# Moving one 4-byte constant beside the epsilons, so that the tiles behind it start 32 bytes earlier

## The chip, the cores and the metric

The kernel runs on one core of a Trainium2 chip, in one launch. The metric is the device time of that core in microseconds (us), the median of several runs. The core has a matrix engine (TensorE, "PE" in the profile; its weight loads are listed apart as "PEld"), a vector engine (VectorE, "DVE"), a scalar engine (ScalarE, "ACT"), a general engine (GpSimd, "POOL") and an engine that here only issues transfers (SyncE, "SP"). All of them share one on-chip memory, SBUF, with 128 partitions. 16 DMA engines move data between SBUF and the device's main memory.

## The reference, cut to what matters

A decoder trunk of two layers on 512 tokens of width 1,024, all in float32:

```python
for layer in range(2):
    xn = rmsnorm(h, norm_mix_g[layer])
    if layer < 1:
        h = h + rwkv7_time_mix(xn, ...)             # recurrence over the tokens, 16 heads of 64
    else:
        h = h + dilated_attention(xn, k_sh, v_sh, w_q, w_o)
    h = h + hier_moe(rmsnorm(h, norm_ffn_g[layer]), ...)   # 16 experts, 2 for each token
    if layer == 0:
        kv = rmsnorm(h, kv_norm_g) @ w_kv           # keys and values that layer 1 reads
return rmsnorm(h, final_norm_g)

# in hier_moe, for each expert e:
hdn = silu(t @ w_gate[e]) * (t @ w_up[e])           # 1024 -> 512
y = y + gate[:, e:e + 1] * (hdn @ w_down[e])        # 512 -> 1024
```

## The kernel before, in words

The work runs in five stages, one after another: the projections of the recurrence (the scope "project"), its chunks of 64 tokens ("chunks"), the experts of layer 0 ("moe0"), the attention ("attn") and the experts of layer 1 ("moe1"). Each stage is a scope with tiles of its own. All engines run programs written out by hand, with semaphores between them; nothing is reordered by a scheduler.

**Where tiles stand.** A tile takes a stretch of bytes that is the same in every partition. Tiles are laid one behind another in the order in which the scopes ask for them, each stretch rounded up to 32 bytes; a scope that ends gives its stretch back. The outermost scope, in `build`, has the constants (identity matrix, masks, epsilons, small helper vectors) and the residual stream `h`. Whatever a stage allocates starts behind its last tile, `quarters`. So the starts in all five stages depend on the sizes of the small constants. One of these is `tokpart`: a single float for each partition, the partition's own number. GpSimd writes it once, and reads it twice in each layer of experts, where the lists of tokens are made (the product that writes the second half of `mtok`).

**Exact products in passes.** Weights and activations of the big products are split in two parts, `hi` (rounded to TensorE's faster float32 format, float32r) and `lo` (the rest), and each product is three passes: hi by hi, hi by lo, lo by hi. In the experts this is `product` (L1452, L1453, L1454); in the project stage it is L365 to L367, in the attention L2451 to L2453. All of these matmuls have 128 rows, 128 columns of the operand that stays and 512 columns of the one that streams, and each has a weight load of its own. In the project stage and in the attention either operand can be the one that streams.

**The experts.** Each expert has six pieces of weights (gate, up and down, two halves of each), of 1,024 KB each; a round is the work on one expert's tokens, at most 128 of them. A piece is loaded as rows of 512 floats:

```python
def load_piece(sp, m, n, slot, kind, e, half):
    sp.wait_ge(m["split_ok"], n + 1)
    ...
    sp.dma_start(raw[slot % 6][:, :].rearrange("p (k n) -> p k n", k=4),
                 w.rearrange("a (k p) n -> p (a k) n", p=P)).then_inc(m["raw_in"][slot % 6], 16)
...
nc.scalar.activation(whi[slot % SPLITS][:, :], raw[slot % 6][:, :], ACT.Copy).then_inc(m["hi_ok"], 1)
...
nc.vector.tensor_tensor(wlo[slot % SPLITS][:, :], raw[slot % 6][:, :], whi[slot % SPLITS][:, :].bitcast(fp32), ALU.subtract).then_inc(m["split_ok"], 1)
```

There are six buffers `raw`. The load of piece n waits for the split of piece n minus 6 (L1435), ScalarE writes `whi` (L1441), VectorE writes `wlo` (L1445, in some places in two halves, L1859), and TensorE runs 12 matmuls on a piece. A round is thus 72 such matmuls, and before them the token rows `xg` (fetched from main memory by an indirect DMA) and between them the hidden values `hid` are turned by transposes (L1464: 16 short ones; L1473: 8). A row `L1464 ... x16` in the timeline marks the start of a round's first transposes. Outputs `yo` go to main memory by another indirect DMA.

The starts of the tiles that the change moves, as the program lays them out, modulo 256 bytes: the six tiles of the recurrence (`rw_r`, `rw_k`, `rw_w`, `rw_a`, `rw_n`, `rw_e1`) and `xT` at 32; in "project" the splits of x and of the weights (`xhi`, `xlo`, `whi`, `wlo`) and the tiles of "chunks" at 64, since `xT` has rows of 513 floats; in "moe0" and "moe1" all big tiles (`raw`, `whi`, `wlo`, `xg`, `xhi`, `xlo`, `hid`, `hhi`, `hlo`, `yo`) at 32; in "attn" the weights (`xhat`, `whi`, `wlo`), the keys, queries and values at 32, and the splits of x and of the attention's output (`xhi`, `xlo`, `oh`, `ol`) at 0. Not moved are `ident` and `par` (128) and `h`, `late`, the masks and `ident2` (160).

Of the kernel before, what the change touches and what calls it, by code (L numbers as in the profile page):

```python
# [5 lines left out]
i32 = mybir.dt.int32  # L6
# [5 lines left out]
P = 128  # L12
T = 512
D = 1024
J = T // P
KT = D // P
HD = 64
H = D // HD
LORA = 64
GLORA = 160  # L20
C = 64
# [2573 lines left out]
def build(nc, io, out):  # L2595
    top = Scope(nc, "all")
    with top:
        g = {
            "ident": top.sb("ident", [P, P]), "par": top.sb("par", [P, P]), "eps": top.sb("eps", [P, 2]),
            "blockones": top.sb("blockones", [P, P]), "chmask": top.sb("chmask", [P, P]), "upper": top.sb("upper", [P, P]), "late": top.sb("late", [P, 4 * P]), "h": top.sb("h", [P, J, D]),  # L2600
            "ident2": top.sb("ident2", [P, C]), "down4": top.sb("down4", [P, 4]), "base16": top.sb("base16", [P, 16]), "tokrow": top.sb("tokrow", [P, J]), "tokpart": top.sb("tokpart", [P, 1]), "ints": top.sb("ints", [P, P], i32), "lowmask": top.sb("lowmask", [P, C]), "bonus": top.sb("bonus", [P, J, H]), "ss": top.sb("ss", [P, J]),
            "gain": top.sb("gain", [P, D]), "br": top.sb("br", [P, 20]), "quarters": top.sb("quarters", [P, 20]),
            "moe_in": top.sem("moe_in"),
            "bank": [top.ps(f"bank{i}", [P, 512]) for i in range(8)],
            "ready": top.sem("constants_ready"),
        }
        g["wr"] = g["late"][:, 0:2 * P].rearrange("p (k n) -> p k n", k=KT)
        g["iota"], g["ones"] = g["late"][:, 2 * P:3 * P], g["late"][:, 3 * P:4 * P]
        io["g_dram"] = nc.dram_tensor("g_dram", [T, D], fp32).ap()
        for i in range(2):  # L2610
            io[f"xn_dram{i}"] = nc.dram_tensor(f"xn_dram{i}", [T, D], fp32).ap()
        io["out_dram"] = nc.dram_tensor("out_dram", [16 * T, D], fp32).ap()
        io["y_dram"] = nc.dram_tensor("y_dram", [T, D], fp32).ap()
        io["v_dram"] = nc.dram_tensor("v_dram", [T, D], fp32).ap()
        with nc.Block() as block:
            @block.gpsimd
            def _(pool):
                ch = Chain(pool, g["ready"])
                ch.inc(nc.gpsimd.memset(g["eps"][:, 0:1], NORM_EPS))
                ch.inc(nc.gpsimd.memset(g["eps"][:, 1:2], GN_EPS))  # L2620
                ch.link(nc.gpsimd.memset(g["ident"][:, :], 0.0))
                nc.gpsimd.affine_select(out=g["ident"][:, :], in_=g["ident"][:, :], compare_op=ALU.not_equal, fill=1.0, base=0,
                                        pattern=[[-1, P]], channel_multiplier=1)

        with Scope(nc, "rwkv") as s:
            rw = {n: s.sb("rw_" + n, [P, KT, T]) for n in ["r", "k", "w", "a", "n", "e1"]}
            rw["xT"] = s.sb("rw_xT", [P, KT, T + 1])
            rw["e2"] = rw["xT"][:, :, 0:T]
            rwkv_project(nc, io, g, rw)
            rw["tmp"] = s.sb("rw_tmp", [P, KT, T])  # L2630
            rwkv_chunks(nc, io, g, rw)
        if _STAGE >= 2:
            moe(nc, io, g, 0)
        if _STAGE >= 3:
            attention(nc, io, g)
        if _STAGE >= 4:
            moe(nc, io, g, 1, out)
            return
        with Scope(nc, "end") as s:
            dump = s.sem("dump")  # L2640
            with nc.Block() as block:
                @block.sync
                def _(sp):
                    sp.dma_start(out[0].rearrange("(j p) d -> p j d", p=P), g["h"][:, :, :]).then_inc(dump, 16)
                    sp.wait_ge(dump, 16)
# [26 lines left out]
```

## Time and profile before

| | |
|---|---|
| Median of 3 runs (lowest to highest) | 1548.17 us (1544.48 to 1556.44) |
| The profiled execution: its time, and the span from the first to the last instruction | 1548.11 us, 1546.3 us |
| Busy share of the span | PE 89%, PEld 69%, DVE 66%, ACT 55%, POOL 25% |
| Mean granted clock of TensorE | 0.951 |
| Moved by DMA | 301.88 MB, of these 192 loads of 1,024 KB for the experts |

The span is one execution under the profiler. Rough borders of the stages in it: project to 230 us, chunks to 520, moe0 to 870, attention to 1190, moe1 to the end. Busy shares are means over stages with different limits.

### The profile page before, as it was taken

The page shows a single profiled execution, that of the slowest core. Times are in us where ns is not written, and L with a number is a line of the kernel's source. Part 1 is how long each engine was busy: PE and PEld are TensorE (multiplying, and loading weights), DVE is VectorE, ACT ScalarE, POOL GpSimd, SP SyncE. Part 2 cuts the span into 40 slices and gives each one's busy share as a digit, 9 for nine tenths or more (in the row PEclk, how much of TensorE's full clock was granted, in tenths as well). Part 3 has the DMA queues.
Part 4 walks back from the last instruction along what each step waited for, and adds up shares of the span by engine and source line. Part 5 has one row for each costly group of instructions (what it writes and reads, how often), then busy time and mean ns, then how long its engine had stood idle before and what let it go on. Part 6 is the DMA issues. An engine that isn't in the chain of part 4 may idle for free. (4 is left out here: it accounts for less than half of the span.)

```text
span 1546.3 us, 29670 instructions
## 1 busy us (share of the span) xinstructions
PE 1374.0 (89%) x11603; PEld 1063.9 (69%) x11603; DVE 1022.1 (66%) x1351; ACT 843.8 (55%) x1263; POOL 392.4 (25%) x419
## 2 busy tenths in 40 slices
PE   3999996776769889999998699999989899999994
PEld 2277586666754477887777487878777677877772
DVE  4637652446644489988887734675454799888886
ACT  5536451434431258877776433544552488777772
POOL 1012063444650003333333200002110122223322
PEclk8999897989999999999999899999988899999997
DMA  5042300053352489999996432121101899999984
GB/s 165 8 163 82 135 2 15 10 149 99 112 173 103 163 290 373 374 369 365 369 367 242 159 117 82 55 83 55 55 28 66 284 363 378 370 373 367 365 312 170
DMA packets 172057, 301.88 MB, mean 195 GB/s; under 512 B 34589, under 2 KB 44957, under 8 KB 171952
## 3 DMA queue, kind: packets, MB, share of 16 engines
q1 hardware_dynamic: 159664, 271.59, 50.5%
q0 software_dynamic: 11232, 24.61, 4.5%
q10 hardware_dynamic: 1056, 4.19, 0.7%
q8 instruction: 76, 1.25, 0.4%
q14 instruction: 29, 0.24, 0.0%
HBM read 279.96 MB, written 34.60 MB: 203 GB/s over the span
## 5 line engine op out<-in xcount | busy, mean ns | idle before, releaser
L1441 ACT ACTIVATE moe_whi<-moe_raw 128x2048 fp32r<-128x2048 f32 x192 | 367.3, 1919 | 81.0 <-DMA moe_raw<-in_moe_w_up_dram 37.8
L1445 DVE TENSOR_TENSOR moe_wlo<-moe_raw,moe_whi 128x2048 fp32r<-128x2048 f32 x162 | 370.1, 2287 | 60.8 <-ACT moe_whi L1441 56.2
L1452 PE MATMUL all_bank<-moe_whi,moe_xhi 128*128 128x512 f32 x512 | 208.9, 408 | 4.1 <-DVE moe_xlo L1501 4.1
L1454 PE MATMUL all_bank<-moe_whi,moe_xlo 128*128 128x512 f32 x512 | 201.1, 393 | 0.0
L1453 PE MATMUL all_bank<-moe_wlo,moe_xhi 128*128 128x512 f32 x512 | 200.7, 392 | 0.0
L1452 PEld LDWEIGHTS all_bank<-moe_whi,moe_xhi 128*128 128x128 f32 x512 | 96.8, 189 | 28.7 <-DVE moe_xlo L1501 4.4
L1454 PEld LDWEIGHTS all_bank<-moe_whi,moe_xlo 128*128 128x128 f32 x512 | 96.8, 189 | 21.2
L1453 PEld LDWEIGHTS all_bank<-moe_wlo,moe_xhi 128*128 128x128 f32 x512 | 97.1, 190 | 18.4
L1452 PE MATMUL all_bank<-moe_whi,moe_hhi 128*128 128x512 f32 x256 | 102.7, 401 | 7.5 <-DVE moe_hlo L1525 4.1
L1622 POOL COPY moe_idxcol<-moe_idx 128x1 int32 (+1 forms) x30 | 28.2, 939 | 312.5 <-PE all_bank L1464 312.5
L1453 PE MATMUL all_bank<-moe_wlo,moe_hhi 128*128 128x512 f32 x256 | 100.9, 394 | 0.0
L1454 PE MATMUL all_bank<-moe_whi,moe_hlo 128*128 128x512 f32 x256 | 100.9, 394 | 0.0
L2129 DVE SCALAR_TENSOR_TENSOR attn_wlo<-attn_xhat,all_par,attn_whi 128x512 fp32r<-128x512 f32 x64 | 43.8, 747 | 80.2 <-ACT attn_whi L2112 80.2
L900 ACT ACTIVATE chunks_pw<-all_bank 128x256 f32<-128x256 f32 x144 | 48.4, 387 | 65.2 <-PE all_bank L1241 42.3
L2451 PE MATMUL all_bank<-attn_xhi,attn_whi 128*128 128x512 f32 x192 | 77.8, 405 | 1.7 <-DVE attn_wlo L2123 1.0
L2453 PE MATMUL all_bank<-attn_xhi,attn_wlo 128*128 128x512 f32 x192 | 75.9, 395 | 0.0
L2452 PE MATMUL all_bank<-attn_xlo,attn_whi 128*128 128x512 f32 x192 | 75.9, 395 | 0.0
L1859 DVE TENSOR_TENSOR moe_wlo<-moe_raw,moe_whi 128x1024 fp32r<-128x1024 f32 x60 | 72.8, 1214 | 0.0
L1025 DVE TENSOR_TENSOR chunks_pw<-all_bank,chunks_pw 64x256 f32<-64x256 f32 x64 | 27.0, 422 | 68.3 <-PE all_bank L1249 66.9
L1540 POOL DMA_INDIRECT out_dram<-moe_yo,moe_outcol x30 | 51.8, 1728 | 54.5 <-ACT moe_yo L1533 29.3
L1452 PEld LDWEIGHTS all_bank<-moe_whi,moe_hhi 128*128 128x128 f32 x256 | 48.9, 191 | 23.7 <-issue 13.9
L1625 POOL DMA_INDIRECT moe_xg<-xn_dram,moe_idxcol x30 | 56.6, 1886 | 25.5 <-POOL moe_idxcol L1622 25.5
(442 smaller groups left out, 2997.2 us busy)
## 6 DMA issues: line engine op xcount, KB each, us to landing
moe_raw<-in_moe_w_gate_dram SPq DMA_DIRECT2D x64, 1024.0 KB, 13.4
moe_raw<-in_moe_w_up_dram SPq DMA_DIRECT2D x64, 1024.0 KB, 14.0
moe_raw<-in_moe_w_down_dram SPq DMA_DIRECT2D x64, 1024.0 KB, 12.6
attn_xhat<-in_w_kv_dram SPq DMA_DIRECT2D x10, 1024.0 KB, 5.2
out_dram<-all_gain SPq DMA_DIRECT2D x16, 512.0 KB, 3.7
attn_xhat<-in_attn_w_q_dram SPq DMA_DIRECT2D x6, 1024.0 KB, 5.0
all_h<-in_rwkv_w_k_dram SPq DMA_DIRECT2D x4, 1024.0 KB, 8.1
all_h<-in_rwkv_w_v_dram SPq DMA_DIRECT2D x4, 1024.0 KB, 5.1
```

Source lines behind the costliest of these rows:

```text
L900: inc(nc.scalar.activation(dst, src, ACT.Copy), name)
L1441: nc.scalar.activation(whi[slot % SPLITS][:, :], raw[slot % 6][:, :], ACT.Copy).then_inc(m["hi_ok"], 1)
L1445: nc.vector.tensor_tensor(wlo[slot % SPLITS][:, :], raw[slot % 6][:, :], whi[slot % SPLITS][:, :].bitcast(fp32), ALU.subtract).then_inc(m[ ...
L1452: nc.tensor.matmul(bank[b][:, :], hi[:, k0 + k, :], wh[:, k, :], start=begin and k == 0, stop=False)
L1453: nc.tensor.matmul(bank[b][:, :], hi[:, k0 + k, :], wl[:, k, :], start=False, stop=False)
L1454: ins = nc.tensor.matmul(bank[b][:, :], lo[:, k0 + k, :], wh[:, k, :], start=False, stop=end and k == 3)
L1540: pool.indirect_dma_start(out_dram, bass.IndirectOffsetOnAxis(ap=outcol[:, :], axis=0), yo[:, :], None, bounds_check=NE * T - 1, oob_is_er ...
L1625: pool.indirect_dma_start(xg[:, :], None, xn_dram, bass.IndirectOffsetOnAxis(ap=idxcol[:, :], axis=0), bounds_check=T - 1, oob_is_err=Fals ...
L1859: ins = nc.vector.tensor_tensor(wlo[slot % SPLITS][:, cols], raw[slot % 6][:, cols], whi[slot % SPLITS][:, cols].bitcast(fp32), ALU.subtract)
L2451: nc.tensor.matmul(out, a[0], b[0], start=begin, stop=False)
L2452: nc.tensor.matmul(out, a[0], b[1], start=False, stop=False)
L2453: return nc.tensor.matmul(out, a[1], b[0], start=False, stop=end)
```

## The change

`eps` gets a third column, and `tokpart` becomes a view of that column; the tile `tokpart` is gone. `eps` had two floats in a stretch of 32 bytes and has three in the same stretch, so what stands between `eps` and `tokrow` stays where it is. All that stood behind `tokpart` starts 32 bytes lower: `ints`, `lowmask`, `bonus`, `ss`, `gain`, `br`, `quarters`, and the tiles of all five stages. Every engine's program has the same instructions in the same order; only addresses differ.

```diff
-            "ident": top.sb("ident", [P, P]), "par": top.sb("par", [P, P]), "eps": top.sb("eps", [P, 2]),
+            "ident": top.sb("ident", [P, P]), "par": top.sb("par", [P, P]), "eps": top.sb("eps", [P, 3]),
...
-            ... "tokrow": top.sb("tokrow", [P, J]), "tokpart": top.sb("tokpart", [P, 1]), "ints": top.sb("ints", [P, P], i32), ...
+            ... "tokrow": top.sb("tokrow", [P, J]), "ints": top.sb("ints", [P, P], i32), ...
...
+        g["tokpart"] = g["eps"][:, 2:3]
```

Starts modulo 256 bytes, before and after:

| tiles | before | after |
|---|---|---|
| `rw_r` to `rw_e1`, `xT` | 32 | 0 |
| project: `xhi`, `xlo`, `whi`, `wlo`; the tiles of chunks | 64 | 32 |
| moe0, moe1: `raw`, `whi`, `wlo`, `xg`, `xhi`, `xlo`, `hid`, `hhi`, `hlo`, `yo` | 32 | 0 |
| attn: `xhat`, `whi`, `wlo`, keys, queries, values | 32 | 0 |
| attn: `xhi`, `xlo`, `oh`, `ol` | 0 | 224 |
| `ident`, `par` (not moved) | 128 | 128 |
| `h`, `late`, masks (not moved) | 160 | 160 |

Between two tiles of one stage the distance is the same before and after.

## Rows read from the trace of the kernel before

**Rows 1.** Windows of the two expert stages: busy us by engine, clock, DMA.

```profile
core 0: us, PE busy (x) PEld busy (x) DVE busy (x) ACT busy (x) POOL busy (x), PEclk, DMA share, GB/s
640.00:700.00 60.00, 60.00 (x324) 47.92 (x323) 54.00 (x42) 48.12 (x43) 16.41 (x13) 1.00 1.02 371
1300.00:1370.00 70.00, 70.00 (x381) 55.95 (x379) 62.12 (x48) 56.02 (x51) 21.35 (x16) 1.00 1.03 372
1420.00:1480.00 60.00, 58.77 (x309) 45.52 (x306) 52.30 (x41) 46.12 (x43) 18.79 (x12) 1.00 1.03 365
```

**Rows 2.** Chain that ended last, in moe1: start us, length us, what.

```profile
1342.29 13.47 DMA moe_raw<-in_moe_w_gate_dram
1355.87 1.93 ACT moe_whi L1441
1357.82 2.30 DVE moe_wlo L1445
1360.30 14.02 DMA moe_raw<-in_moe_w_gate_dram
```

**Rows 3.** Timeline of PE: start us, us, what; where rounds begin in moe0.

```profile
580.43 0.71 PE L1464 MATMUL all_bank<-all_ident,moe_xg 64*128 64x64 f32 x16
...
722.99 0.71 PE L1464 MATMUL all_bank<-all_ident,moe_xg 64*128 64x64 f32 x16
...
816.02 0.71 PE L1464 MATMUL all_bank<-all_ident,moe_xg 64*128 64x64 f32 x16
```

**Rows 4.** The same in moe1.

```profile
1249.43 0.71 PE L1464 MATMUL all_bank<-all_ident,moe_xg 64*128 64x64 f32 x16
...
1320.71 0.71 PE L1464 MATMUL all_bank<-all_ident,moe_xg 64*128 64x64 f32 x16
1321.35 0.50 PE L1452 MATMUL all_bank<-moe_whi,moe_xhi 128*128 128x512 f32 x1
...
1338.53 0.71 PE L1464 MATMUL all_bank<-all_ident,moe_xg 64*128 64x64 f32 x16
...
1374.17 0.71 PE L1464 MATMUL all_bank<-all_ident,moe_xg 64*128 64x64 f32 x16
...
1484.53 0.71 PE L1464 MATMUL all_bank<-all_ident,moe_xg 64*128 64x64 f32 x16
```

**Rows 5.** Whom ACT waited for, 1374 to 1485 us: us in total, times, longest.

```profile
ACT moe_whi L1441 <- DMA moe_raw<-in_moe_w_up_dram: 14.9, 11, 1.5
ACT moe_whi L1441 <- DMA moe_raw<-in_moe_w_down_dram: 5.8, 12, 0.8
```

**Rows 6.** Timeline of PE, project stage: products in an unbroken run.

```profile
120.11 0.39 PE L365 MATMUL all_bank<-project_xhi,project_whi 128*128 128x512 f32 x1
...
122.83 0.39 PE L365 MATMUL all_bank<-project_xhi,project_whi 128*128 128x512 f32 x1
```

**Rows 7.** Timeline of PE, moe1: products in an unbroken run.

```profile
1333.00 0.39 PE L1452 MATMUL all_bank<-moe_whi,moe_hhi 128*128 128x512 f32 x1
...
1337.08 0.39 PE L1452 MATMUL all_bank<-moe_whi,moe_hhi 128*128 128x512 f32 x1
```

**Rows 8.** Timeline of PE, attention: products in an unbroken run.

```profile
930.09 0.40 PE L2452 MATMUL all_bank<-attn_wlo,attn_xhi 128*128 128x512 f32 x1
...
932.43 0.40 PE L2453 MATMUL all_bank<-attn_whi,attn_xlo 128*128 128x512 f32 x1
```

**Rows 9.** DMA issues of the page: KB each, median us from issue to landing.

```profile
rwkv_rw_w<-in_rwkv_w_o_dram SPq DMA_DIRECT2D x2, 512.0 KB, 5.3
rwkv_rw_xT<-in_rwkv_w_o_dram SPq DMA_DIRECT2D x2, 512.0 KB, 4.4
rwkv_rw_n<-in_rwkv_w_o_dram SPq DMA_DIRECT2D x2, 512.0 KB, 6.1
rwkv_rw_a<-in_rwkv_w_o_dram SPq DMA_DIRECT2D x2, 512.0 KB, 4.9
```

**Rows 10.** One line of the program each: count, duration ns min/median/max, first and last start.

```profile
L237 DVE TENSOR_TENSOR project_wlo<-all_h,project_whi x12: 2218/2293/3307, 49.3 to 218.7; 128x2048 fp32r<-128x2048 f32 x12
...
L1445 DVE TENSOR_TENSOR moe_wlo<-moe_raw,moe_whi x162: 2274/2291/2347, 548.4 to 1513.0; 128x2048 fp32r<-128x2048 f32 x162
```

More of the change, by code:

```diff
@@ L2598, in build @@
         g = {
-            "ident": top.sb("ident", [P, P]), "par": top.sb("par", [P, P]), "eps": top.sb("eps", [P, 2]),
+            "ident": top.sb("ident", [P, P]), "par": top.sb("par", [P, P]), "eps": top.sb("eps", [P, 3]),
             "blockones": top.sb("blockones", [P, P]), "chmask": top.sb("chmask", [P, P]), "upper": top.sb("upper", [P, P]), "late": top.sb("late", [P, 4 * P]), "h": top.sb("h", [P, J, D]),
-            "ident2": top.sb("ident2", [P, C]), "down4": top.sb("down4", [P, 4]), "base16": top.sb("base16", [P, 16]), "tokrow": top.sb("tokrow", [P, J]), "tokpart": top.sb("tokpart", [P, 1]), "ints": top.sb("ints", [P, P], i32), "lowmask": top.sb("lowmask", [P, C]), "bonus": top.sb("bonus", [P, J, H]), "ss": top.sb("ss", [P, J]),
+            "ident2": top.sb("ident2", [P, C]), "down4": top.sb("down4", [P, 4]), "base16": top.sb("base16", [P, 16]), "tokrow": top.sb("tokrow", [P, J]), "ints": top.sb("ints", [P, P], i32), "lowmask": top.sb("lowmask", [P, C]), "bonus": top.sb("bonus", [P, J, H]), "ss": top.sb("ss", [P, J]),
             "gain": top.sb("gain", [P, D]), "br": top.sb("br", [P, 20]), "quarters": top.sb("quarters", [P, 20]),
```

## The prediction

> **What bounds the kernel now.** The change moves addresses and nothing else, so I looked for the places where a transfer or an instruction that became a little shorter or longer would move the end. I read the windows first. In the two stages of the experts, the largest part of the time, TensorE is busy in all of 640 to 700 us and of 1300 to 1370 us at a granted clock of 1.00, while the 16 DMA engines are as full as they can be: share 1.02 and 1.03, 371 and 372 GB/s [rows 1]. Two engines are at their limit together, so it must be seen which one sets the pace. The chain that ended last goes through the loads in the late part of moe1: a load of 13.5 to 14.0 us, the split by ScalarE of 1.93 us, the split by VectorE of 2.30 us, and the next load into the same buffer [rows 2]. That chain alone would make one believe that transfers are everything.
>
> The starts of rounds tell it better. From 1320.71 to 1338.53 us is a round of 17.82 us [rows 4], and it is the same number all the way from 1249.43 to 1374.17 us: 124.74 us are 7 rounds of 17.82. In moe0 the 8 rounds from 580.43 to 722.99 us take 142.56 us, 17.82 each [rows 3]. So steady a number is that of an engine which never waits: TensorE runs at its own pace there, on pieces that were loaded ahead. After that the lead is used up. The 5 rounds from 722.99 to 816.02 us take 93.03 us, 18.61 each, and the 6 rounds from 1374.17 to 1484.53 us take 110.36 us, 18.39 each [rows 3, 4]; there ScalarE waits for weights to land, 14.9 us for up and 5.8 us for down [rows 5], and TensorE is 58.77 of 60 us busy [rows 1]. The DMA engines are full all along; they are only a little slower than TensorE, and it takes some 7 to 8 rounds until that shows.
>
> What a faster part can give back is small for that reason. If transfers cost nothing, the late rounds fall to 17.82: 93.03 - 5 x 17.82 = 3.93 us in moe0 and 110.36 - 6 x 17.82 = 3.44 us in moe1, 7.4 us together. If TensorE alone were faster, the DMA engines, already at their limit, would set the pace from the start, and nothing is won in the experts.
>
> **The change part by part.** *The copy of the constant.* GpSimd writes it into `eps` instead of a tile of its own, and reads it there. The instructions are the same ones in the same places, a column of one float either way: 0.
>
> *Products.* The matmuls of the experts have both operands at 32 modulo 256, and go to 0. What one costs is the distance between two starts in an unbroken run (the rows' own 0.39 us overlaps with the next). 18 steps from 1333.00 to 1337.08 us are 4.08 us, 0.2267 us each [rows 7]. In the project stage, where both operands stand at 64, 12 steps from 120.11 to 122.83 us are 2.72 us, 0.2267 us each [rows 6]. So the step from 64 to 32 is free, and since the project's tiles make just that step, they change nothing: 0. In the attention the same form of matmul takes longer: 10 steps from 930.09 to 932.43 us are 2.34 us, 0.234 us each, 3% more [rows 8]. There the weights stand at 32 and the split x at 0. The trace has two readings for it. Either what counts is how the two operands stand to each other: equal in the two quick stages, 32 bytes apart in the slow one. Or an operand at a multiple of 256 is itself the slow one. By the first reading nothing changes anywhere, for within a stage the distance stays: 0 and 0 in the experts, 0 and 224 in the attention, again 32 apart. By the second the experts' matmuls get slower (a rival, below). I take the first: the slow step is the same whichever of the two streams, and placing both operands alike gave one and the same time in the two places that the trace has. The nearest row is 0.2267, so the value is 0.
>
> *Transposes.* `ident` stays and `xg` moves, so the two, 32 apart modulo 64 before, stand alike after. 16 transposes take 0.64 us until the next product [rows 4]; with the 8 of `hid` a round has 24. If each lost or gained as much as the attention's matmul differs, 0.007 us, that would be 24 x 0.007 = 0.17 us a round, 5 us over 32 rounds. These are plain float32 and no row of that kind shows a cost of place, so I take 0, with 5 us to either side as bounds.
>
> *Splits.* VectorE's split reads and writes tiles at 160 and 64 in the project stage in 2293 ns (median) and tiles at 32 in the experts in 2291 ns [rows 10]. Place does not show: 0.
>
> *Transfers.* The rows of 2,048 bytes that make up a piece land at 0 instead of 32 modulo 256. No transfer of the trace lands at 0, so the cost has to be bounded. The nearest rows are the loads of the recurrence's output weights: the loads into `xT`, whose rows of 513 floats put each next row 4 bytes further from the grid, land in 4.4 us, those into `rw_w`, `rw_n` and `rw_a` at 32 modulo 256 in 5.3, 6.1 and 4.9 us [rows 9]. The worst placed is the quickest, so neighbours on the queue matter there and place does not. I take 0 for it. The other end is that place does matter at 256 and the loads get at least 4% faster; then the 7.4 us above are all that TensorE leaves to win. A loss would need a reason, and an address on a coarser grid gives none, so that end is 0.
>
> The Trainium skill has a rule here, in "DMA: Bandwidth & Descriptors", section "How a descriptor splits into AXI transactions": a transfer's descriptor is cut at multiples of 256 bytes, and one that starts off that grid fetches from the boundary below and pays for the unused bytes in beats of 32 bytes. It is stated for reads; if it held for the landing side too, a row of 2,048 bytes would go from 65 beats to 64, an estimate of 1.5% from that page. By that the late rounds would be 18.3 instead of 18.6 us, and the sum would be some 4 to 7 us instead of 0. The loads into `xT` do not bear it out, though no row here starts at a multiple of 256.
>
> The sum is 0: the span stays at 1546.3 us, the execution at 1548.11 us, which is within 0.1 us of the median of 1548.17 us, so the median stays at 1548.
>
> **The rivals.** *Quicker transfers.* Against it stand the four loads above; for it the share of 1.03, at which any saving counts. It shows only in the late rounds, up to 7.4 us: 1548.2 - 7.4 = 1540.8 us.
>
> *Multiples of 256 slow the matmul.* For it: the one place where an operand stands there has 0.234 instead of 0.2267 us [rows 6 to 8]. Against it: the same figure follows from the distance between the operands. If one operand cost 0.007 us and two cost 0.0133 us, a matmul of the experts would take 0.240 us and a round 17.82 + 72 x 0.0133 = 18.78 us. From 580.43 to 816.02 us 13 rounds now take 18.12 us each, from 1249.43 to 1484.53 us 18.08 [rows 3, 4]. TensorE would be the bound in all of them: (18.78 - 18.10) x 26 = 18 us, and 2 to 3 us more in the first rounds, which are at TensorE's pace now: about 1568 us. It decides from where a round of TensorE exceeds those 18.10 us, that is from (18.10 - 17.82) / 72 = 0.004 us a matmul. With 0.007 us it is a round of 18.3 us and 5 to 7 us, about 1554 us.
>
> *Both limits give way.* For more than 1% the mean round must fall by 15.5 / 32 = 0.48 us, which takes a matmul quicker by 0.003 us or more and transfers quicker by some 4% at once: about 1532 us. Nothing in the rows speaks for both.
>
> *The change does not do what it says.* Not all tiles come to multiples of 256: the split x of the attention leaves one (0 to 224), and the project's tiles go from 64 to 32. If only the absolute place of the attention's x were what made it slow, its products would gain 0.007 us each; they take no more than the stage's 320 us (870 to 1190), and 3% of that is 9.6 us at most: 1539 us.
>
> **How the numbers follow.** No change: 0.74. Quicker transfers, up to 7.4 us: 0.09. The gain in the attention: 0.04. A matmul slower by 0.007 us, still within 1%: 0.04. Slower by over 1%: 0.05. Both limits: 0.04. A measurement of this kernel can tell about 1% from no change, 15.5 us; the runs of before alone lie 12 us apart. Cases within 1% add up to 0.91; a part of it goes to both sides for what no row shows: faster 0.06, same 0.87, slower 0.07. The range takes in the two gains of 7 to 10 us, 1538, and the highest run of before with the milder slow case above, 1557.
>
> **What would show it.** In the profile after, a round at TensorE's own pace should again be 17.82 us, and a matmul 0.2267 us in the experts and 0.234 us in the attention. If the second has come down to 0.227, place counted by itself; if the first has gone up, multiples of 256 cost. The late rounds of the experts should again be 18.4 to 18.6 us at a DMA share of 1.03; 17.8 to 18.2 there would be quicker transfers. I would be wrong if any of these moved by more than 1%, or if an engine showed another duration for a tile that only changed its place.

## The result, and the profile after

| | before | after |
|---|---|---|
| Median of 10 runs each (lowest to highest) | 1548.14 us (1541.65 to 1556.44) | 1533.81 us (1529.46 to 1540.2) |
| Ratio, with its 95% interval | | 0.9907 [0.9886, 0.9928] |
| The profiled execution: time, span | 1548.11 us, 1546.3 us | 1533.26 us, 1531.5 us |
| Mean granted clock of TensorE | 0.951 | 0.949 |

The change made the kernel 0.93% faster. That is just under the 1% that was called no change, but the interval leaves 1 well outside, and the time lies below the forecast range of 1538 to 1557 us. The two profiled spans differ by 14.8 us, as the medians do (14.3 us), at the same clock.

The windows of the expert stages after, with the columns of [rows 1]; the last window ends at 1470 us, because the stage now ends earlier:

```profile
core 0: us, PE busy (x) PEld busy (x) DVE busy (x) ACT busy (x) POOL busy (x), PEclk, DMA share, GB/s
640.00:700.00 60.00, 60.00 (x324) 47.90 (x323) 54.80 (x43) 48.66 (x45) 16.65 (x13) 1.00 1.03 377
1300.00:1370.00 70.00, 70.00 (x380) 55.97 (x379) 63.08 (x49) 57.12 (x53) 19.93 (x17) 1.00 1.03 379
1420.00:1470.00 50.00, 50.00 (x262) 40.13 (x261) 45.23 (x36) 40.87 (x37) 16.79 (x13) 1.00 1.02 378
```

The DMA share is what it was, 1.02 to 1.03. What went up is what the engines moved in that time: 371 to 377, 372 to 379, 365 to 378 GB/s. In the late window TensorE is now busy in all of it.

The round starts after, which answer to [rows 3] and [rows 4], with the last product of each stage (timeline of PE: start us, length us, what). In the last of a stage's 16 rounds other transposes stand where the rounds before have those of L1464, the four of L1994. So the last mark of L1464 is not the start of the last round, and one full round lies between it and L1994:

```profile
579.27 0.71 PE L1464 MATMUL all_bank<-all_ident,moe_xg 64*128 64x64 f32 x16
...
811.01 0.71 PE L1464 MATMUL all_bank<-all_ident,moe_xg 64*128 64x64 f32 x16
...
828.89 0.66 PE L1994 MATMUL all_bank<-all_ident,moe_xg 128*128 128x128 f32 x4
...
843.00 0.39 PE L1454 MATMUL all_bank<-moe_whi,moe_hlo 128*128 128x512 f32 x1
...
1241.08 0.71 PE L1464 MATMUL all_bank<-all_ident,moe_xg 64*128 64x64 f32 x16
...
1472.83 0.71 PE L1464 MATMUL all_bank<-all_ident,moe_xg 64*128 64x64 f32 x16
...
1504.80 0.39 PE L1454 MATMUL all_bank<-moe_whi,moe_hlo 128*128 128x512 f32 x1
```

The row of L1994 in moe0 and the last product of each stage before, from the same view:

```profile
835.99 0.66 PE L1994 MATMUL all_bank<-all_ident,moe_xg 128*128 128x128 f32 x4 [1.42 <-DVE moe_xg L1874]
...
851.58 0.39 PE L1454 MATMUL all_bank<-moe_whi,moe_hlo 128*128 128x512 f32 x1
...
1520.10 0.39 PE L1454 MATMUL all_bank<-moe_whi,moe_hlo 128*128 128x512 f32 x1
```

The 13 rounds of moe0 from 579.27 to 811.01 us take 231.74 us, those of moe1 from 1241.08 to 1472.83 us 231.75 us: 17.83 us each, early and late. The lead of the loads is no longer used up.

Whom ScalarE waited for in the last six rounds, 1366 to 1473 us (columns of [rows 5]):

```profile
ACT moe_hhi L1520 <- PE all_bank L1473: 7.2, 6, 1.2
ACT moe_whi L1441 <- PE all_bank L1454: 4.8, 6, 0.8
ACT moe_yo L1533 <- PE all_bank L1454: 4.1, 13, 0.3
ACT moe_sg L1508 <- PE all_bank L1454: 3.0, 6, 0.5
```

The waits for weights to land, 14.9 and 5.8 us before, are gone; ScalarE waits for TensorE now. The page's list of DMA issues says the same (KB each, median us from issue to landing); before, the three expert loads took 13.4, 14.0 and 12.6 us, the two of the attention 5.2 and 5.0:

```profile
moe_raw<-in_moe_w_gate_dram SPq DMA_DIRECT2D x64, 1024.0 KB, 9.7
moe_raw<-in_moe_w_up_dram SPq DMA_DIRECT2D x64, 1024.0 KB, 10.3
moe_raw<-in_moe_w_down_dram SPq DMA_DIRECT2D x64, 1024.0 KB, 8.7
attn_xhat<-in_w_kv_dram SPq DMA_DIRECT2D x10, 1024.0 KB, 5.1
...
attn_xhat<-in_attn_w_q_dram SPq DMA_DIRECT2D x6, 1024.0 KB, 4.9
```

The loads of the attention moved from 32 to 0 modulo 256 too, and take what they took: their queue is not full. The matmuls have their old steps: the same timeline, products in an unbroken run in moe1 (18 steps, 4.08 us, 0.2267 us each, as in [rows 7]) and in the attention (10 steps, 2.34 us, 0.234 us each, as in [rows 8]):

```profile
1324.68 0.39 PE L1452 MATMUL all_bank<-moe_whi,moe_hhi 128*128 128x512 f32 x1
...
1328.76 0.39 PE L1452 MATMUL all_bank<-moe_whi,moe_hhi 128*128 128x512 f32 x1
```

```profile
922.14 0.39 PE L2452 MATMUL all_bank<-attn_wlo,attn_xhi 128*128 128x512 f32 x1
...
924.48 0.39 PE L2453 MATMUL all_bank<-attn_whi,attn_xlo 128*128 128x512 f32 x1
```

**Where the 14.8 us went**, from one mark to the next in the two traces:

| stretch | before, us | after, us | difference |
|---|---|---|---|
| start to the second round's mark in moe0 | 580.43 | 579.27 | -1.16 |
| 13 rounds of moe0 | 235.59 | 231.74 | -3.85 |
| moe0's last mark to the second round's mark in moe1 | 433.41 | 430.07 | -3.34 |
| 13 rounds of moe1 | 235.10 | 231.75 | -3.35 |
| moe1's last mark to the end | 61.77 | 58.67 | -3.10 |

In both stages the last product also moves nearer to the last mark of L1464: from 35.56 to 31.99 us behind it in moe0, from 35.57 to 31.97 us in moe1. That is 3.6 us each, and it explains the third and the fifth row. Two things stand in this stretch. The full round from the mark to L1994 took 19.97 us in moe0 and 19.90 in moe1, and takes 17.88 and 17.87 us: it was late as the rounds before it were, and that is 2.1 and 2.0 us. What is left of the last expert, from L1994 to the last product, took 15.59 and 15.67 us and takes 14.11 and 14.10 us, 1.5 and 1.6 us less, and this is no wait for a load. In the trace before, the granted clock stands at the lower of its two levels (0.5 of full speed, 1.2 GHz) for some 3.4 us of its last products; in the trace after it does not fall there, although TensorE stood idle for 0.88 and 1.31 us just ahead of these products in both. The steps before and the clock in moe0, before and after (first the timeline of PE before, 5 steps of 0.426 us, then the windows, columns as above):

```profile
845.33 0.63 PE L1453 MATMUL all_bank<-moe_wlo,moe_hhi 128*128 128x512 f32 x1
...
847.46 0.63 PE L1452 MATMUL all_bank<-moe_whi,moe_hhi 128*128 128x512 f32 x1
```

```profile
844.00:848.00 4.00, 3.23 (x8) 2.62 (x9) 2.87 (x3) 0.15 (x1) 3.43 (x2) 0.57 0.78 252
```

```profile
837.00:841.00 4.00, 3.33 (x15) 2.77 (x16) 2.77 (x3) 0.35 (x2) 3.39 (x3) 1.00 0.77 253
```

The place of the weights does not decide this fall. Among the kernels below that keep six buffers in use, it is missing in both stages of raw_off_grid, where weights land at 32 (14.10 and 14.11 us from L1994's row to the last product), and it is there in moe0 of raw_only_at_0, where they land at 0 (15.59 us). In all, the traces have it in 7 of 12 stages with the weights off the multiples of 256 and in 2 of 10 with the weights on them, which leaves open whether place makes it more likely. So the waits for loads explain 11.3 of the 14.8 us (7.2 in the 13 rounds, 4.1 in the two rounds behind the last marks), and 3.1 us are the clock in the two last experts.

### The profile page after: what moved, and what is told of

Its sections match the earlier page's. It is cut to its first block and busy times, and to the rows that moved or that the text cites. A ratio compares the mean times of both kernels' runs of the same rounds, so it can differ in the third digit from the quotient of the medians.

```text
span 1531.5 us, 29670 instructions
## 1 busy us (share of the span) xinstructions
PE 1370.8 (90%) x11603; PEld 1068.5 (70%) x11603; DVE 1021.7 (67%) x1351; ACT 848.3 (55%) x1263; POOL 382.2 (25%) x419
## 5 line engine op out<-in xcount | busy, mean ns | idle before, releaser
L1445 DVE TENSOR_TENSOR moe_wlo<-moe_raw,moe_whi 128x2048 fp32r<-128x2048 f32 x162 | 370.0, 2287 | 36.3 <-ACT moe_whi L1441 32.0
L1622 POOL COPY moe_idxcol<-moe_idx 128x1 int32 (+1 forms) x30 | 34.2, 1139 | 313.5 <-PE all_bank L1464 313.5
L237 DVE TENSOR_TENSOR project_wlo<-all_h,project_whi 128x2048 fp32r<-128x2048 f32 x12 | 29.7, 2477 | 48.6 <-ACT project_whi L233 48.6
L1536 POOL COPY moe_outcol<-moe_outidx 128x1 int32 (+1 forms) x30 | 53.9, 1795 | 23.4 <-DMA out_dram<-moe_yo,moe_outcol 23.4
```

Of the source, the lines that this page charges most:

```text
L1536: nc.gpsimd.tensor_copy(outcol[:, :], outidx[:, bass.ds(col, 1)]).then_inc(m["oc_ok"], 1)
```

## What the packets show

The trace also has a record for each packet. A row of 512 floats is a packet of 2,048 bytes; token rows and outputs (`xg`, `yo`) are packets of 4,096 bytes. I counted their durations between 620 and 780 us, where the DMA engines are full, for each kernel that follows (for the two with the split's operand exchanged in layer 1, from 1320 us to 1470 and 1460 us; for the two with two pieces, from 640 to 900 us). "32" and so on is the start modulo 256 of the tiles named:

| kernel | `raw` at | others at | 2,048 bytes in 84 ns or less | 85 to 100 ns | 4,096 bytes in 159 ns or less |
|---|---|---|---|---|---|
| before | 32 | 32 | 47.8% | 50.8% | 36.0% |
| after | 0 | 0 | 97.8% | 0.5% | 100% |
| undo_places | 32 | 32 | 49.7% | 48.7% | 38.0% |
| places_at_64 | 64 | 64 | 51.5% | 47.1% | 36.3% |
| places_at_128 | 128 | 128 | 57.1% | 41.5% | 42.0% |
| raw_only_at_0 | 0 | 32 | 98.0% | 0.4% | 100% |
| raw_off_grid | 32 | 0 | 53.3% | 44.9% | 59.3% |
| splits_not_from_raw_32 | 32 | 32 | 51.4% | 46.9% | 37.0% |
| splits_not_from_raw_0 | 0 | 0 | 98.0% | 0.4% | 100% |
| two_pieces_32 | 32 | 32 | 91.2% | 1.5% | 97.6% |
| two_pieces_0 | 0 | 0 | 91.9% | 1.1% | 98.1% |

In the kernel before, under full load, half of the rows of weights take some nanoseconds more than the quick ones (mostly 87 or 88 ns, where a quick one takes 84), and with rows that land at 0 this half is gone. The mean of a row falls from 90.6 to 88.8 ns in this window. In the late rounds it is enough for the gain: the durations of all packets, added up and divided by 16 engines, fall from 19.15 to 18.37 us a round in moe0 (the 5 rounds up to the last mark) and from 19.00 to 18.31 us in moe1 (6 rounds), by 4.1 and 3.6%, and the rounds themselves fall by 4.2 and 3.1%. In a lightly loaded stretch (the attention, 900 to 1000 us) there is no such half at either place: 93.1% are quick before, 90.8% after.

Landing is not the only end in SBUF where place shows. In the project stage, eight stores of 512 KB go out in two groups of four, `g_dram<-rwkv_rw_n` and `v_dram<-rwkv_rw_r`, and read rows of 4,096 bytes from tiles that the change moves; the DMA share is 0.91 and 0.96 in these two stretches of the trace before (77 to 84 us, 182 to 189 us). In all six traces with these tiles at 32, 64 or 128, 38.1 to 53.1% of a group's 512 packets take 159 ns or less, in all seven with the tiles at 0 80.1 to 84.2%.

## The experiments

My theory after the result: a row of weights that lands off the multiples of 256 costs the DMA engines more, and this shows only while many transfers are under way. Its rivals: the moved constant or the tiles between (not the places) made the gain; a start at a multiple of 64 or 128 would do; the engines that read `raw` or the products that read the splits got quicker; it is the place of some other tile. Each ratio below is against the kernel before, on the same chip, with its 95% interval.

**undo_places.** The constant stays in `eps`, but a tile of 32 bytes takes its old place, so that all that stands behind has its old start:

```diff
-... "tokrow": top.sb("tokrow", [P, J]), "ints": ...
+... "tokrow": top.sb("tokrow", [P, J]), "pad": top.sb("pad", [P, 8]), "ints": ...
```

> The constant stays in the third column of the epsilons, and 32 unused bytes stand where its tile was, so every tile behind it is back at its old address. If places alone made the change quicker, this runs like the kernel before: 1548 us, ratio 1.00, late rounds of the experts at 18.4 to 18.6 us, and some 87.8 ns per packet of the weight queue. If the moved constant itself made it quicker, it runs like the changed kernel: 1534 us, ratio 0.99, all rounds at 17.83 us.

Measured: 1548.47 us, 0.9996 [0.9979, 1.0014]. Round marks in moe1 (timeline of PE), five rounds apart, 18.64 us each, and ScalarE's wait from 1374 to 1485 us:

```profile
1392.55 0.71 PE L1464 MATMUL all_bank<-all_ident,moe_xg 64*128 64x64 f32 x16
...
1485.75 0.71 PE L1464 MATMUL all_bank<-all_ident,moe_xg 64*128 64x64 f32 x16
```

```profile
ACT moe_whi L1441 <- DMA moe_raw<-in_moe_w_up_dram: 13.0, 9, 1.5
```

The late rounds and the wait are back. The moved constant is worth nothing that shows (0.2% to either side); the places are worth the gain.

**places_at_64 and places_at_128.** The changed kernel with a tile of 64 or 128 bytes as the last of the constants, so that everything behind it stands 64 or 128 bytes off the multiples of 256:

```diff
-... "quarters": top.sb("quarters", [P, 20]),
+... "quarters": top.sb("quarters", [P, 20]), "pad": top.sb("pad", [P, 16]),
```

(32 columns in the second.)

> The changed kernel with 64 unused bytes behind the small constants: the tiles of the experts stand at 64 modulo 256 instead of 0. If the grid that counts is 256 bytes wide, rows that land there are as slow as at 32: late rounds of 18.4 to 18.6 us, 1548 us, ratio 1.00. If it is 64 bytes wide, nothing changes against 0: all rounds 17.83 us, 1534 us, ratio 0.99.

> The same with 128 unused bytes: the tiles of the experts at 128 modulo 256. Slow (1548 us, late rounds 18.4 to 18.6 us) if the grid is 256 bytes; quick (1534 us, rounds of 17.83 us) if it is 64 or 128 bytes. With the run at 64 this gives the width.

Measured: 1544.6 us, 0.9973 [0.9956, 0.9989], and 1544.29 us, 0.9966 [0.9948, 0.9983]. Round marks in moe1, five rounds apart, at 64 and then at 128:

```profile
1387.37 0.71 PE L1464 MATMUL all_bank<-all_ident,moe_xg 64*128 64x64 f32 x16
...
1479.08 0.71 PE L1464 MATMUL all_bank<-all_ident,moe_xg 64*128 64x64 f32 x16
```

```profile
1391.33 0.71 PE L1464 MATMUL all_bank<-all_ident,moe_xg 64*128 64x64 f32 x16
...
1482.11 0.71 PE L1464 MATMUL all_bank<-all_ident,moe_xg 64*128 64x64 f32 x16
```

The rounds take 18.34 and 18.16 us, where the last five of the kernel before take 18.41. About 0.3% of the 0.93% is there, and the slow half of the packets nearly whole. The time is neither of the two that were expected, 1548 and 1534 us, but nearer to the first. Multiples of 64 and 128 do not do. Where the third of the gain that is there comes from is not shown.

**raw_only_at_0 and raw_off_grid.** Which tile is it? In the first, tiles of filler in the experts' scope put `raw` alone at 0 and leave the rest of the stage at 32; in the second, `raw` alone is at 32:

```diff
+        pad0 = s.sb("pad0", [P, 8])
         xn = s.sb("xn", [P, J, D])
...
+        pad1 = s.sb("pad1", [P, 56])
         raw = [s.sb(f"raw{i}", [P, PIECE]) for i in range(6)]
+        pad2 = s.sb("pad2", [P, 8])
```

```diff
+        pad1 = s.sb("pad1", [P, 8])
         raw = [s.sb(f"raw{i}", [P, PIECE]) for i in range(6)]
+        pad2 = s.sb("pad2", [P, 56])
```

> The changed kernel, but in the two stages of the experts only the six buffers in which weights land stand at multiples of 256; all other tiles there are back at 32 modulo 256. If the landing of the weights is what got quicker, this keeps nearly all of the gain: rounds of 17.83 us, 1534 to 1536 us, ratio 0.99. If it is the engines' access to their own tiles, or the fetch of the tokens, the late rounds are back at 18.4 to 18.6 us and the time at 1546 to 1548 us.

> The reverse of the run with the buffers alone: in the stages of the experts the six buffers in which weights land stand at 32 modulo 256, all other tiles at 0. If the landing of the weights is the whole matter, this is as slow as before: late rounds at 18.4 to 18.6 us, 1546 to 1549 us, ratio 1.00. If the fetched token rows and the stored outputs also pay for their place, part of the gain stays: 1540 to 1545 us.

Measured: 1536.38 us, 0.9921 [0.9892, 0.9951], and 1546.31 us, 0.9984 [0.9968, 1.0001]. Round marks in moe1, six rounds apart, of the first kernel and of the second, and the second's wait of ScalarE between them:

```profile
1367.16 0.71 PE L1467 MATMUL all_bank<-all_ident,moe_xg 64*128 64x64 f32 x16
...
1474.08 0.71 PE L1467 MATMUL all_bank<-all_ident,moe_xg 64*128 64x64 f32 x16
```

```profile
1371.36 0.71 PE L1466 MATMUL all_bank<-all_ident,moe_xg 64*128 64x64 f32 x16
...
1481.22 0.71 PE L1466 MATMUL all_bank<-all_ident,moe_xg 64*128 64x64 f32 x16
```

```profile
ACT moe_whi L1443 <- DMA moe_raw<-in_moe_w_up_dram: 16.2, 12, 1.5
```

17.82 us a round with `raw` alone at 0, 18.31 us with all but `raw` there. The gain goes with the tile on which weights land, and not with the operands of the products, the token rows or the outputs. The packets of `xg` and `yo` stand at 32 in the first kernel and are all quick; in the second they stand at 0, and only 59.3% are. It is the rows of weights that hold them up. The filler also puts `raw` 256 bytes further in the first kernel than in the changed one (76,288 instead of 76,032), so a multiple of 256 is enough, and it need not be one of 512.

**splits_not_from_raw_32 and splits_not_from_raw_0.** `raw` is also what ScalarE and VectorE read for the splits. Here the splits of layer 1 read a tile of the same shape elsewhere, in the old places and in the new ones. The loads stay, but the weights of that layer are left out of its sums:

```diff
+        full = h[:, 0:2, :].rearrange("p a b -> p (a b)")
+        weights = lambda i: raw[i][:, :] if layer == 0 else full
...
-            nc.scalar.activation(whi[slot % SPLITS][:, :], raw[slot % 6][:, :], ACT.Copy)...
+            nc.scalar.activation(whi[slot % SPLITS][:, :], weights(slot % 6), ACT.Copy)...
...
+                dve.wait_ge(main["split_ok"], 6 + 6 * NE)
                 dve.wait_ge(comb_in[j], 32 * taken)
```

(VectorE's splits are edited alike; the wait stands at the head of the stage's last step, which writes that tile.)

> Left out: in the experts of layer 1 ScalarE and VectorE split two rows of the residual stream instead of the weights, so nothing reads the buffers in which the weights land (the loads, their order and all waits stay, and the sums of that layer are meaningless). All tiles at the addresses of the kernel before (32 modulo 256). If the landing alone is slow off the grid, late rounds of moe1 are still at 18.3 to 18.7 us. If it was the engines reading the buffers that held up the landing, they are at 17.83 us.

> The same with the addresses of the changed kernel (0 modulo 256). Both theories: rounds of 17.83 us in both stages of the experts, and a time like the changed kernel's.

Measured: 1547.79 us, 1.0004 [0.9982, 1.0025], and 1532.98 us, 0.991 [0.9883, 0.9938]. Round marks in moe1, six rounds apart, in the old places and then in the new:

```profile
1370.55 0.71 PE L1466 MATMUL all_bank<-all_ident,moe_xg 64*128 64x64 f32 x16
...
1481.13 0.71 PE L1466 MATMUL all_bank<-all_ident,moe_xg 64*128 64x64 f32 x16
```

```profile
1365.51 0.71 PE L1466 MATMUL all_bank<-all_ident,moe_xg 64*128 64x64 f32 x16
...
1472.47 0.71 PE L1466 MATMUL all_bank<-all_ident,moe_xg 64*128 64x64 f32 x16
```

18.43 and 17.83 us a round: all as with the splits that read `raw`. What place changes is the transfer itself, and not the engines that read `raw` behind it.

**two_pieces_32 and two_pieces_0.** Does it take many transfers at once? A load now waits for the split of the piece two before it instead of six, so that at most two pieces are under way:

```diff
-            sp.wait_ge(m["split_ok"], n + 1)
+            sp.wait_ge(m["split_ok"], n + (5 if m is main else 1))
```

(The first has the filler tile of undo_places as well.)

> Each load of a piece waits for the split of the piece two before instead of six before, so at most two loads are under way at once; addresses of the kernel before. The stages of the experts get much slower, since a load and its splits no longer overlap with four others. If place costs something only where many transfers are under way together, this and its twin at 0 take the same time within 0.3%. If each row pays for its place at any load, the twin at 0 is quicker by 3% of the transfer time or more, some 1%.

> The same with the addresses of the changed kernel: as the run before within 0.3% by the first theory, about 1% quicker by the second.

Measured: 1938.03 us, 1.2517 [1.2473, 1.2561], and 1923.61 us, 1.2471 [1.2398, 1.2543]. The windows (columns as above) of the first and of the second:

```profile
1500.00:1700.00 200.00, 137.44 (x610) 103.38 (x609) 102.94 (x78) 90.56 (x80) 31.25 (x26) 0.85 0.68 223
```

```profile
1500.00:1700.00 200.00, 144.51 (x649) 109.89 (x650) 108.46 (x81) 96.22 (x89) 36.72 (x28) 0.86 0.70 229
```

The page's DMA issues of the first and of the second:

```profile
moe_raw<-in_moe_w_gate_dram SPq DMA_DIRECT2D x64, 1024.0 KB, 6.7
moe_raw<-in_moe_w_up_dram SPq DMA_DIRECT2D x64, 1024.0 KB, 5.2
moe_raw<-in_moe_w_down_dram SPq DMA_DIRECT2D x64, 1024.0 KB, 6.3
```

```profile
moe_raw<-in_moe_w_gate_dram SPq DMA_DIRECT2D x64, 1024.0 KB, 6.7
moe_raw<-in_moe_w_up_dram SPq DMA_DIRECT2D x64, 1024.0 KB, 5.1
moe_raw<-in_moe_w_down_dram SPq DMA_DIRECT2D x64, 1024.0 KB, 5.7
```

The two intervals overlap, so the times do not settle it: the second median is 0.7% lower, the ratio 0.4%, which is between the 0.3% and the 1% that were expected by the two theories, and some of the cost may be left (the loads of down land in 6.3 and 5.7 us). The packets do tell: at a DMA share of 0.68 to 0.70, 91.2 and 91.9% of the rows are quick, where under full load it was 47.8 and 97.8%. The slow half needs the DMA engines fuller than that.

**attn_same_place and attn_64_apart.** These are for the other price of place that the trace has, the 0.234 us of a matmul in the attention. After the change the weights stand at 0 and the split x at 224. One tile of filler puts the split x (and the split of the attention's output, which takes its place later) at 0 too, or at 64 with 24 columns:

```diff
+        pad = s.sb("pad", [P, 8])
         with nc.sbuf_tensor("attn_xhi", [P, KT, T], fp32r) as xhi, ...
```

> The changed kernel with 32 unused bytes in the attention ahead of the split x, which then stands at 0 modulo 256 like the weights, instead of 224. If a matmul takes longer where its two operands stand 32 bytes apart, the products of the attention fall from 0.234 to 0.227 us each; some 950 of them, 6 us: 1527 us, ratio 0.987. If an operand at a multiple of 256 is slow by itself, they rise to 0.240 us, and the time to 1540 us. If place does not matter there, 1534 us.

> The same with 96 unused bytes: the split x of the attention at 64, the weights at 0. If the distance counts modulo 64, this is as quick as the same place: 0.227 us a matmul, 1527 us. If it counts modulo 128 or 256, it stays at 0.234 us or so, and 1534 us.

Measured: 1531.41 us, 0.989 [0.9867, 0.9914], and 1532.94 us, 0.9909 [0.988, 0.9937]. Products of the attention in an unbroken run (timeline of PE), of the first kernel (12 steps) and of the second (29 steps):

```profile
924.80 0.39 PE L2452 MATMUL all_bank<-attn_whi,attn_xhi 128*128 128x512 f32 x1
...
927.52 0.39 PE L2452 MATMUL all_bank<-attn_whi,attn_xhi 128*128 128x512 f32 x1
```

```profile
923.15 0.39 PE L2454 MATMUL all_bank<-attn_whi,attn_xlo 128*128 128x512 f32 x1
...
929.92 0.40 PE L2453 MATMUL all_bank<-attn_wlo,attn_xhi 128*128 128x512 f32 x1
```

2.72 us are 0.2267 us a step with both operands at 0; 6.77 us are 0.233 us with the operands 64 apart. This second figure holds where the weights stream. Where x streams and the weights stay, the steps of attn_64_apart are shorter: 0.227 us in the mean for `xhi` by `whi` (170 steps), 0.229 for `xlo` by `whi` (192), 0.231 for `xhi` by `wlo` (170). Over the whole attention the mean step in unbroken runs is 0.2332 us after the change, 0.2308 us with the operands 64 apart and 0.2277 us with both at 0. So what counts is how the two stand to each other, and at 64 also which of them streams.

In the profiled executions the stretch of the attention's products falls from 309.02 us (869.43 to 1178.45, after the change) to 305.86 us (869.77 to 1175.62) with both at 0, a gain of 3.2 us where 6 had been expected. Not every pair of traces can be compared in this way: most of them, these two among them, have some 3 us near 1040 us at the lower level of the clock. Without that, splits_not_from_raw_32, whose operands stand 32 apart, has 306.47 us, and attn_64_apart 304.81 us. The median with both at 0 is 2.4 us below that of the changed kernel, the best of this study, but the two intervals overlap, so the times of the kernel do not tell it from the changed one.

## Why the prediction was wrong

**The picture of the bound was right.** TensorE sets the pace while the lead lasts, the DMA engines in the late rounds, and the late rounds were what there was to win. After the change they take 17.83 us; the prediction gave 17.82 as TensorE's own pace.

**The step that failed is the transfers' term.** The prediction put it at 0 on the strength of the loads into `xT`, `rw_w`, `rw_n` and `rw_a` [rows 9]. Those are loads in rows of 1,024 bytes, in a stage whose engines are not full (a DMA share of 0.56 and 0.67 at 415 to 430 and 438 to 455 us). The runs show little cost of place in such a stretch: of the 1,024-byte packets between 400 and 460 us 88.6% take 46 ns or less before and 95.2% after, and with two pieces under way, and in the attention, the quick share of the rows of weights does not depend on it. The row was not near to the case that it stood for. In the expert stages the engines are full, and there half of the packets were the slow ones: a row that lands at 0 instead of 32 is worth 3.6 to 4.1% of the packets' time in the late rounds, and 11.3 us of waits in the profiled execution. The prediction did name the share of 1.03, "at which any saving counts", and gave the rival built on it 0.09.

**The cap on that rival was also too low.** 7.4 us came from the 5 and 6 late rounds up to the last mark of L1464, and these rounds gave 3.85 and 3.35 us, 7.2 together. The full round behind that mark was left out: it took 19.97 and 19.90 us where TensorE's pace is 17.82, and gave 4.1 us more in the two stages. With it the cap would have been 11.6 us and the rival's time 1536.6 us. The 1533.81 us that were measured lie lower still. In the profiled executions the further difference is mostly the 3.1 us at the lower clock in the two last experts of the kernel before, which the place of the weights does not decide; it stood in no term of the prediction. That the rival "both limits give way" had been worked out to about 1532 us does not make it right: the matmul of the experts did not change.

**The rule of the Trainium skill** ("DMA: Bandwidth & Descriptors", section "How a descriptor splits into AXI transactions") pointed the right way where the row taken did not: a start off the 256-byte grid costs. It is stated for what a descriptor reads, and there the trace agrees in direction (the stores above, 46.7 to 51.2% quick at 32 and 80.1 to 81.8% at 0). For the loads of weights it was not stated: here the reads of weights from main memory are the same in all kernels, and their landing side alone was moved. Its count of beats does not fit: an estimate from it is 64 beats for a row that starts at 0, 65 at 32, 66 at 64 and 68 at 128, so 128 should be the worst, and it measured 0.9966 against 0.9996 at 32. The 1.5% that the prediction worked out from it is also less than half of the 3.6 to 4.1% of packets' time that the late rounds gave. The number of pieces into which a row is cut, by an estimate from the same section 8 on the grid and 9 off it wherever it starts, puts the three starts off the grid level, which is nearer to what was measured, but no run shows those pieces.

**The other steps held.** The copy of the constant: 0 (undo_places). Matmuls: 0.2267 us in the experts and 0.234 us in the attention, unchanged, and of the two readings of the latter the distance between the operands is the right one (attn_same_place). So nothing is left of the rival that multiples of 256 slow the matmul. Transposes: rounds are TensorE's own 17.83 us, where they were 17.82. Splits: L1445 takes 2291 ns and L237 2292 ns in the median, where they took 2291 and 2293 [rows 10].

**What stays open.** 1.16 us of the gain lie before the second round's mark in moe0, and are put down to nothing here: that mark stands anywhere from 577.53 to 583.88 us in the traces with six buffers in use, with no clear order by place. How a DMA engine comes to lose the time, why the loss needs the engines so full, where a third of the gain at 64 and 128 comes from, and what makes the clock fall in one last expert and not in another, the records do not show.

## What to carry to other kernels

Where DMA engines are full and tiles are filled by rows of some KB, start these tiles at multiples of 256 bytes within a partition, and so the tiles from which such rows are stored; a few bytes among the constants of an outer scope decide it for every tile behind them. A busy share at its limit does not say that transfers are as quick as they can be, so look at the durations of packets and at GB/s, and price a transfer by rows taken under the same load. When a cap is worked out from the rounds that wait, count those behind the last mark as well, and look at the granted clock there before the rest is put down to the change.

## What the runs showed of the hardware

- Under full load a row of 2,048 bytes that lands at 32 modulo 256 takes over 84 ns about half of the time, one at 0 in 2% of the cases; starts at 64 and 128 are little better than 32 (48.5% and 42.9%). The mean is 90.6 ns at 32 and 88.8 ns at 0.
- The slow rows hold up packets of other transfers: the 4,096-byte packets of `xg` and `yo` take over 159 ns in 64% of the cases beside rows that land at 32, and in none beside rows that land at 0, though they stand at 32 themselves (raw_only_at_0); at 0 themselves beside rows at 32 it is 41% (raw_off_grid).
- The DMA share was 1.02 to 1.03 at 371 GB/s and at 379 GB/s alike.
- Stores that read rows of 4,096 bytes from SBUF show it too: at a DMA share of 0.91 to 0.96, 46.7 to 51.2% of their packets take 159 ns or less at 32 modulo 256 (before), 80.1 to 81.8% at 0 (after).
- A matmul of 128x512 in float32r takes 0.2267 us when both operands start alike modulo 256, and 0.234 us when they start 32 bytes apart. At 64 bytes apart it took 0.233 us where the operand at 0 streamed, and 0.227 to 0.231 us where the one at 64 did. Between alike and 32 apart that is 3% of each such matmul, but only about 1% of the attention's stretch (3.2 of 309 us).
